# Turning the first three gated FFN blocks on TensorE instead of with transfers

### Which function is being tuned?

```python
mod = silu(c) @ w_ada + b_ada          # nine vectors of 2048: shift, scale and gate of each part
h = rmsnorm(x, g_ffn1_pre) * (1 + sc1) + sh1
y = (silu(h @ w1_gate) * (h @ w1_up)) @ w1_down     # w1_gate, w1_up: 2048 x 5632
x = x + 0.5 * gt1 * rmsnorm(y, g_ffn1_post)
```

### Which lines change?

Blocks 0, 1 and 2 are gated by VectorE (`gated`), turned by eight TensorE transposes into the two banks of `tps` (`turn_open`), and split from there by ScalarE (`hi_open`) and VectorE (`lo_open`). Blocks from the fourth on go the old way; `moved(m)` renumbers their counts.

```diff
+        def moved(m):
+            return m - (OPEN_FF - 1) + 1
 
         def _(pool):
-            for m in range(2 * FB):
-                pool.wait_ge(s_turned, m + 1)
+            for m in range(OPEN_FF - 1, 2 * FB):
+                pool.wait_ge(s_turned, moved(m))
...
+            def hi_open(m):
+                for k in range(2):
+                    n = tp["open"] + 2 * m + k
+                    act.wait_ge(t_full, n + 1)
+                    nc.scalar.activation(hid_hi[:, 4 * m + 2 * k:4 * m + 2 * k + 2, :],
+                                         tps[:, n % 2, :].rearrange("p (c t) -> p c t", c=2),
+                                         ACT.Copy).then_inc(t_hi, 1)
...
                 elif at % 2 == 0:
-                    if at > 2:
-                        hi_hid(at // 2 - 2)
-                    silu(pl["gu1"][at // 2], before=at // 2 - 1 if at else None, w=2)
+                    if at:
+                        hi_open(at // 2 - 1)
+                    silu(pl["gu1"][at // 2], w=2, t_prev=tp["open"] + at if at else None)
...
-                        if f == "1" and start == OPEN_FF and u == 3:
-                            hi_hid(start - 2)
...
+            def lo_open(m):
+                for k in range(2):
+                    n = tp["open"] + 2 * m + k
+                    c = slice(4 * m + 2 * k, 4 * m + 2 * k + 2)
+                    dve.wait_ge(t_hi, TH["open"] + 2 * m + k + 1)
+                    nc.vector.tensor_tensor(hid_lo[:, c, :], tps[:, n % 2, :].rearrange("p (c t) -> p c t", c=2),
+                                            hid_hi[:, c, :], ALU.subtract).then_inc(t_taken["v"], 1)
...
             for n, b in enumerate(pl["gu1"][:OPEN_FF]):
-                def last_open(n=n):
-                    hidden(pl["gu1"][n - 1], (lambda: lo_hid(n - 2)) if n > 1 else None)
-                run(b, {3: last_open} if n else None, start=0 if n else 1)
+                run(b, {3: lambda: gated(pl["gu1"][n - 1])} if n else None, start=0 if n else 1)
+                if n:
+                    lo_open(n - 1)
...
-                        if f == "1" and start == OPEN_FF:
-                            lo_hid(start - 2)
...
+            def turn_open(m):
+                for k in range(2):
+                    transposes(tp["open"] + 2 * m + k,
+                               [s[:, t, c * P:(c + 1) * P] for c in (2 * k, 2 * k + 1) for t in range(TT)])
...
+                if turn == 3 and at % 2 == 0 and at:
+                    pe.wait_ge(evac[1], v // 2)
+                    turn_open(at // 2 - 1)
```

More of the change, by code:

```diff
@@ L157, in make_plan @@
         fills("mod" + f, 8 if f == "1" else 4, "a" if f == "1" else "va")
+        if f == "1":
+            fills("open", 2 * (OPEN_FF - 1), "v")
         fills("gate" + f, 4, "a")
@@ L362, in build @@
         n_th = 0
-        for k, n in (("mod1", 8), ("modmix", 8), ("qa", 2), ("kv", 1), ("mod2", 8)):
+        for k, n in (("mod1", 8), ("open", 2 * (OPEN_FF - 1)), ("modmix", 8), ("qa", 2), ("kv", 1), ("mod2", 8)):
             TH[k] = n_th
@@ L561, in _ @@
         def _(pool):
-            for m in range(2 * FB):
-                pool.wait_ge(s_turned, m + 1)
-                if m:
-                    pool.wait_ge(hid_ready, m)
+            for m in range(OPEN_FF - 1, 2 * FB):
+                pool.wait_ge(s_turned, moved(m))
+                if m >= OPEN_FF:
+                    pool.wait_ge(hid_ready, moved(m) - 1)
                 for b in range(NQ):
@@ L668, in modulate_piece, with silu @@
                 hi_piece(cp, h_hi)
-            def silu(b, before=None, w=8):
+            def silu(b, before=None, w=8, t_prev=None):
                 act.wait_ge(w_used, b.w + w)
                 if before is not None:
-                    act.wait_ge(s_turned, before + 1)
+                    act.wait_ge(s_turned, moved(before))
+                if t_prev is not None:
+                    act.wait_ge(t_full, t_prev)
                 for t in range(TT):
@@ L676, in silu @@
                 ins.then_inc(evac[b.g % 2], 1)
+            def hi_open(m):
[5 more added lines that the diff above has]
+                                         ACT.Copy).then_inc(t_hi, 1)
             def hi_hid(m):
-                act.wait_ge(hid_landed[m // FB], 16 * NQ * NQ * (m % FB + 1))
+                act.wait_ge(hid_landed[m // FB], 16 * NQ * NQ * (moved(m) if m < FB else m % FB + 1))
                 for t in range(TT):
@@ L1115, in gate_columns, with gated @@
                                                col[:, post:post + KD], ALU.mult, ALU.mult).then_inc(gate_ready, 1)
-            def hidden(b, between=None):
+            def lo_open(m):
[5 more added lines that the diff above has]
+                                            hid_hi[:, c, :], ALU.subtract).then_inc(t_taken["v"], 1)
+            def gated(b):
                 g = b.g + 1
@@ L1124, in hidden @@
                 ins.then_inc(evac[g % 2], 1)
-                if between is not None:
-                    between()
+            def hidden(b):
+                gated(b)
                 dve.drain()
@@ L1134, in lo_hid @@
             def lo_hid(m):
-                dve.wait_ge(hid_rounded, m + 1)
+                dve.wait_ge(hid_rounded, moved(m))
                 for t in range(TT):
@@ L1717, in _ @@
                 gate_rows("ffn" + f, tp["gate" + f])
-                pe.wait_ge(hid_ready, m0 + FB - 1)
+                pe.wait_ge(hid_ready, moved(m0 + FB - 1) - 1)
                 for n, b in enumerate(pl[down]):
@@ L1722, in _ @@
                         if n == 0 and u == 20:
-                            pe.wait_ge(hid_ready, m0 + FB)
+                            pe.wait_ge(hid_ready, moved(m0 + FB - 1))
                         if f == "1" and n in (1, 3) and u == 6:
```

### Where does the old version spend its time?

How to read it: one execution, slowest core, us unless ns; L and a number is a source line. 1 busy time by engine, 2 the same in 40 slices (tenths; PEclk the granted TensorE clock), 3 DMA queues, 4 the chain that set the end, 5 groups by cost and what they waited for, 6 DMA issues and landing times.

```text
span 1890.4 us, 23049 instructions
## 1 busy us (share of the span) xinstructions
PE 1841.1 (97%) x8840; PEld 1548.6 (82%) x8840; DVE 1341.8 (71%) x1438; ACT 895.5 (47%) x1145; POOL 172.4 (9%) x356
## 2 busy tenths in 40 slices
PE   6999799999999999999999999999999999999998
PEld 6888677888887888889989888888888888888886
DVE  4998688888888888788675777777655555544444
ACT  4688534344443344465446546444444444444443
POOL 0000421111120000000000000111111111200000
PEclk9999999999999999999999999999999999999999
DMA  9998789999999999858884484999767777655553
GB/s 373 398 372 274 256 284 351 322 348 330 346 324 332 321 325 339 287 168 284 281 277 130 144 279 137 321 305 300 247 203 201 204 208 203 203 196 195 194 191 133
DMA packets 247658, 500.23 MB, mean 265 GB/s; under 512 B 27270, under 2 KB 37884, under 8 KB 247292
## 3 DMA queue, kind: packets, MB, share of 16 engines
q1 hardware_dynamic: 235408, 486.67, 76.9%
q0 software_dynamic: 11264, 11.56, 2.0%
q10 hardware_dynamic: 876, 0.53, 0.1%
HBM read 485.04 MB, written 2.10 MB: 258 GB/s over the span
## 4 chain that ended last, share of the span: by engine, by line
PE 86%; DMA 5%; DVE 4%; ACT 2%; DVEq 1%; issue 1%; POOL 1%; SPq 0%; ACTq 0%
PE pair L1491 25%; PE pair L1493 25%; PE pair L1492 25%; PE pair L1543 2%; PE pair L1540 2%; PE pair L1542 2%; DMA raw<-in_w_up 1%; DMA raw<-in_w_down 1%; DVE w_lo L943 1%; DMA start_raw<-in_w_ada 1%; PE tps L1574 1%; POOL y L568 1%; DVE acc L957 1%; PE mps L1608 1%; ACT w_hi L583 1%
## 5 line engine op out<-in xcount | busy, mean ns | idle before, releaser
L583 ACT ACTIVATE w_hi<-raw 128x1024 fp32r<-128x1024 f32 x634 | 667.6, 1056 | 867.8 <-PE pair L1493 411.8
L943 DVE TENSOR_TENSOR w_lo<-raw,w_hi 128x1024 fp32r<-128x1024 f32 x634 | 767.9, 1216 | 415.7 <-ACT w_hi L583 413.3
L1491 PE MATMUL pair<-w_hi,h_hi 128*128 128x512 f32 (+1 forms) x1656 | 648.1, 391 | 19.5 <-DVE w_lo L943 19.3
L1493 PE MATMUL pair<-w_hi,h_lo 128*128 128x512 f32 (+1 forms) x1656 | 644.5, 389 | 0.0
L1492 PE MATMUL pair<-w_lo,h_hi 128*128 128x512 f32 (+1 forms) x1656 | 644.4, 389 | 0.0
L1491 PEld LDWEIGHTS pair<-w_hi,h_hi 128*128 128x128 f32 x1656 | 312.6, 189 | 88.6 <-DVE w_lo L943 23.0
L1493 PEld LDWEIGHTS pair<-w_hi,h_lo 128*128 128x128 f32 x1656 | 312.2, 189 | 64.4
L1492 PEld LDWEIGHTS pair<-w_lo,h_hi 128*128 128x128 f32 x1656 | 312.5, 189 | 62.9
L568 POOL DMA_DIRECT2D y<-y x352 | 172.2, 497 | 1483.3 <-DVE y L1130 1419.6
L957 DVE SCALAR_TENSOR_TENSOR acc<-raw,c_col,acc 128x1024 f32<-128x1024 f32 x210 | 269.8, 1285 | 26.3 <-DMA raw<-in_w_ada 7.3
L1491 PE MATMUL pair<-w_hi,hid_hi 128*128 128x512 f32 x704 | 275.0, 391 | 1.9 <-DVE w_lo L943 1.8
(11 more groups left out here) (211 smaller groups left out, 916.5 us busy)
## 6 DMA issues: line engine op xcount, KB each, us to landing
raw<-in_w_ada SPq DMA_DIRECT2D x224, 512.0 KB, 4.6
raw<-in_w_gate SPq DMA_DIRECT2D x176, 512.0 KB, 4.5
raw<-in_w_up SPq DMA_DIRECT2D x176, 512.0 KB, 4.6
raw<-in_w_down SPq DMA_DIRECT2D x176, 512.0 KB, 4.7
start_raw<-in_w_ada SPq DMA_DIRECT2D x64, 512.0 KB, 7.5
raw<-in_w_in SPq DMA_DIRECT2D x56, 512.0 KB, 4.7
raw<-in_w_o SPq DMA_DIRECT2D x32, 512.0 KB, 4.8
y<-y POOLq DMA_DIRECT2D x352, 32.0 KB, 3.7
```

What stands on the lines that cost most here:

```text
L583: nc.scalar.activation(w_hi[:, w % HI_RING, :, 0:n], raw[:, r % RING, :, 0:n], ACT.Copy).then_inc(hi_ready, 1)
L943: nc.vector.tensor_tensor(w_lo[:, r % RING, :, 0:n], raw[:, r % RING, :, 0:n], w_hi[:, w % HI_RING, :, 0:n], ALU.subtract).then_inc(raw_us ...
L1491: nc.tensor.matmul(o, hi, wh, start=first and kk == 0, stop=False, skip_group_check=added)
L1493: ins = nc.tensor.matmul(o, lo, wh, start=False, stop=last and kk == 1, skip_group_check=added)
```

### How fast was the old version?

| | |
|---|---|
| time, median of 3 runs | 1888.97 us (1887.54 to 1889.72) |
| profiled execution | 1892.17 us, span 1890.4 us |
| TensorE matmul busy | 1841.1 us, 97% |
| VectorE busy | 1341.8 us, 71% |
| ScalarE busy | 895.5 us, 47% |
| GpSimd busy | 172.4 us, 9% |
| mean granted clock | 0.996 |

### Faster or slower?

| | before | after |
|---|---|---|
| time, median (4 runs each) | 1888.94 us (1887.54 to 1889.72) | 1874.65 us (1871.93 to 1876.27) |
| profiled execution | 1892.17 us, span 1890.4 us | 1871.93 us, span 1870.1 us |
| TensorE matmul busy | 1841.1 us | 1833.5 us |
| first SiLU of the last turn, start | 187.71 us | 183.71 us |
| SiLU of the fifth block, start | 271.07 us | 250.16 us |

The account below looks back on a forecast made before the run. TensorE sets the end but starves in the opening: 14.9 us stops + 5.1 us clock - 3.4 us transposes = 16.6 us, less 2 us coming back, 14.6 us off 1888.97: 1874.4 us, between 1867 and 1884.

Parts of the forecast that it names:

- 14.9 us of stops: From 184 to 262 us: TensorE waits 14.9 us, in four stops, for VectorE's low halves of weights.
- the clock's term: Same stretch: granted clock falls to 0.83 and 0.66 in two stretches of 10 us, worth 5.1 us.
- a saving of 16.6 us: Opening stage: 20 us lost to stops and lowered clock, less 3.4 us for the added transposes.
- Eight transposes were to cost 1.14 us: TensorE's turns of the first three blocks: eight added transposes each, 3.4 us in all, all on the path.
- The product was to be ready: At each turn: product formed while TensorE computes the next two units, over 5 us, so it should be ready.
- The feared stop of 7 us at each turn: Three turns: ScalarE's PSUM round trip stops TensorE, 21 + 3.4 us spent, 1893.4 us; slower by over 0.2% had 0.05.
- ScalarE's rounding was said to wait for the transfers: Opening before the change: rounding waits for GpSimd's sixteen transfers, issued in about 2.5 + 4.9 us, the last landing in 4.83 us.
- No gain was taken for fewer transfers on the DMA engines: First three blocks: transfers leave the loop; the saving counted only stops and clock, less transposes, with no term for DMA load.
- 2 us were to come back later: After the stage: 2 us lost again to a weight stream with little to spare and short waits at the turns.

### Why was the prediction right, and where a step of it was not?

The main cause: before the change ScalarE and VectorE, each in program order, stood still for the turned block in the middle of the weights' stream, and TensorE starved behind them. With TensorE turning the block and the low part placed behind all of a block's weight units, TensorE's stops from 184 to 262 us fell from 14.9 to 1.4 us. That the waiting costs, and not the traffic, is shown from both sides. Putting waits for the same transfers back beside the new turns brought the time back to that of the kernel before, ratio 0.9996 (0.9983 to 1.0010). Putting the same 48 transfers back with no wait by ScalarE or VectorE in the stage kept the time 12.7 us below that of the kernel before, where the change alone took 14.3 us.

- The forecast had the stage lose 14.9 us of stops and 5.1 us of lowered clock, and a saving of 16.6 us there. The stops held; the clock's term was over-sized. Part of the low clock lay inside the stops, which counts that time twice; while TensorE worked it cost 4.1 us. The stage, first to fifth SiLU, went from 83.4 to 66.4 us, 16.9 us less. The granted clock is 1.00 in every stretch from 190 to 260 us after the change, where it had been 0.83 and 0.66 in two of 10 us. The Trainium skill, "TensorE: Matmul & The Clock Gate", section "Part 4: PE-mode transpose", says that a transpose doesn't count as PE-busy in the same way; three turns of 0.87 us between full matmuls did not lower the clock here.
- Eight transposes were to cost 1.14 us, 3.4 us in all: over-sized. They took 0.87 us a block, 2.6 us in all. With the stops that were left in the stage (0.5 us) the sum is 14.9 + 4.1 - 2.6 - 0.5 = 15.9 us, and 1.0 us of the measured 16.9 us isn't accounted for. The starts of SiLU are ScalarE's, so they mark TensorE's progress only roughly.
- The product was to be ready when TensorE comes to the turn: held. TensorE goes from the matmuls into the transposes without a stop, and ScalarE waits 0.7 us in all for them. The feared stop of 7 us at each turn did not come.
- ScalarE's rounding was said to wait for the transfers, and all engines to stand behind this loop. For the larger part this held, but it named one cause where there is more. Before the change VectorE waited 6.64 and 5.54 us for the first two roundings. ScalarE began the first with no wait for a landing, behind weight units of its own; yet the block had landed only 1.2 us earlier. With 4 of 16 transfers the data had landed 4.6 us before the first rounding, and still the period from rounding to rounding was 14.85 us (18.05 us with all 16), against 10.9 us that TensorE needs for a block (11.8 us from turn to turn after the change, 0.87 us of it transposes), and TensorE stopped for 6.1 us. So of the 14.9 us of stops about 8.8 went with three quarters of the transfers. The change took 4.7 of the other 6.1 us. It put the low part behind the fourth weight unit, took the transposes (1.30 us a block) off VectorE and dropped the last transfers; which of these did it is argued and not shown. With the rounding placed earlier beside the 4 transfers one wait fell from 5.01 to 2.32 us and the stops to 4.7 us, so the order has a part in it. The sum held since it was taken from TensorE's stops, whatever their cause.
- No gain was taken for fewer transfers on the DMA engines, rightly in the main. The same 48 transfers as pure traffic gave 1876.8 us against 1889.5 us before, with no stop of TensorE from 190 to 240 us; the stage was 1.5 us longer with them.
- 2 us were to come back later, as the stream has little to spare: not settled. In the profiled execution after the change the six blocks behind the stage took 271.6 us against 269.3 us, and TensorE waited there 5.4 us for weights against 2.6 us. But over the profiled executions of all eight kernels measured here these blocks took 266.1 to 272.3 us, without a relation to how early they began: with the pure traffic they took 268.8 us, with 4 transfers and the earlier rounding 266.1 us. So the 2.3 us lie within a spread that no run explains. With 8 of 16 transfers 8.7 us were won in the stage and only 2.9 us in the time, which is open too.

The forecast time, 1874.4 us, was met within 0.3 us. Much of that is luck: the clock's term was 1.0 us too large and the transposes' 0.8 us too large, which nearly cancel, 1.0 us is unaccounted for, the 2 us are not shown, and single runs of the changed kernel spread over 4 us.

### What carries over to other kernels?

Size a change by the stops of the engine that sets the end, and add the clock's fall only where that engine worked; who caused the stops may be read wrongly and the sum still holds. For the cause, look whether the engine of the instruction that was waited for had been idle ahead of it, and when the data had landed. If it started right behind another instruction and the data had long been there, the wait is the program's order, and shorter transfers won't cure it; if the data had landed just before, shorter transfers still help, up to that point. A side result that the next block needs belongs behind the work that feeds the busiest engine, in every queue that it passes.

### What did the runs show of the hardware that was not expected?

- 48 transfers of 32 KB beside the weight stream, with the DMA engines at 0.88 to 1.04 of their time from 190 to 240 us, cost little: the stage took 67.90 us with them and 66.45 us without.
- GpSimd's issuing pauses by count. In the changed kernel with the transfers put back and one wait left, GpSimd issues 16 and 5, pauses for 4.23 us, issues 11 and 10, and pauses for 5.00 us, so both times after 21 issues:

```profile
190.75 7.95 POOL L575 DMA_DIRECT2D y<-y  x16 [190.30 <-DVE s L1157]
204.14 2.44 POOL L575 DMA_DIRECT2D y<-y  x5 [5.44 <-DMA y<-y]
210.81 5.38 POOL L575 DMA_DIRECT2D y<-y  x11 [4.23 <-issue]
221.78 4.89 POOL L575 DMA_DIRECT2D y<-y  x10 [5.59 <-DMA y<-y]
231.67 2.95 POOL L575 DMA_DIRECT2D y<-y  x6 [5.00 <-issue]
```

  In the kernel before the pauses stand after 16 + 5, 11 + 10 and 6 + 15 issues (1.73, 1.77 and 4.70 us). With 8 transfers a block the first comes after 8 + 8 + 5 (3.97 us), with 4 a block after 4 + 4 + 4 + 9 (4.11 us). There is an exception: in the kernel of the rows above the next pause came only after 6 + 16 + 5. What the pause waits for isn't shown by the trace.
- The granted clock fell while TensorE stood still, and only the low clock behind the stop cost time. In the same kernel with one wait left, the stop of 9.24 us and the work behind it:

```profile
232.58:241.82 9.24, 0.00 (x1) 0.00 (x1) 2.41 (x3) 2.11 (x2) 2.65 (x7) 0.68 0.51 178
241.82:250.00 8.18, 8.18 (x27) 6.60 (x28) 7.96 (x7) 1.06 (x1) 7.19 (x15) 0.74 0.43 115
```

  From 236.0 to 241.8 us the clock was at 0.50, its lower level of 1.2 GHz. Behind it 8.18 x 0.26 = 2.1 us of full speed were lost; the 9.24 x 0.32 = 3.0 us of the stop itself cost nothing more.
